# Turning finished softmax rows inside the last attention units of a hybrid attention and experts layer

### Which function is being tuned?

```python
def reference(...):                       # one layer, 512 tokens + 16 meta tokens, width 1024, float32
    hn = rms_norm(h, attn_norm[l])
    proj = jnp.matmul(hn, w_in[l])
    ...
    # 4 differential heads: w = softmax(q1 k1 + bias) - lam * softmax(q2 k2 + bias), out = w @ v
    a_out = diff_attention(dq[:, :, 0], dq[:, :, 1], dk[:, :, 0], dk[:, :, 1], dv, lam, rel_table, length)
    a_out = rms_norm(a_out, diff_norm[l]) * (1.0 - lambda_init)       # per head, 128 columns
    # 8 stick-breaking heads of 64 columns
    s_out = rms_norm(stick_breaking(heads(sq), heads(sk), heads(sv)), sb_norm[l])
    mixed = jnp.concatenate([a_out ..., s_out ...], axis=-1)          # 512 + 512 columns
    h = h + jnp.matmul(mixed, w_out[l])
    # 16 experts of 1024 -> 512 -> 1024, two per token
    h = h + hier_moe(rms_norm(h, ffn_norm[l]), w_group[l], w_router[l], w_gate[l], w_up[l], w_down[l])
    return rms_norm(h, final_norm)[:, N_META:]
```

### What does the change do?

Two new events stand in the list. "mturn" (turn, copy and rest of a tile's softmax rows) comes in the last two units for tiles 0 and 1, and after the last unit's turn for tile 2; only tile 3 is turned behind the list, after output projection 9. Output projection 8 is split around the turn of the last unit. "norm_mul" is VectorE's scaling of a finished tile's rows, which stood in norm_df; it now comes behind the scores of the unit after next. The order in which the banks are used follows.

```diff
@@ after_projection
-    uses = []
-    for kind in range(2):
-        t, w, turn = TT * kind, 2 * TT * kind, ("split", "turn")[kind]
-        uses += [(turn, t), (turn, t + 1), ("wout", w), (turn, t + 2), ("wout", w + 1), (turn, t + 3)]
-        uses += [("wout", w + i) for i in range(2, 2 * TT)]
-    return uses
-AFTER_PROJECTION = after_projection()
-BANK_USES = [use for use in AFTER_PROJECTION if use[0] != "split"]
+    last = 2 * TT - 1
+    uses = [("wout", w) for w in range(last)]
+    for i in range(TT):
+        uses += [("mturn", TT + i), ("wout", last + i)]
+    return uses + [("wout", w) for w in range(last + TT, 4 * TT)]
+BANK_USES = after_projection()
+IN_TAIL = BANK_USES.index(("wout", 2 * TT + 1))
@@ timeline
             events.append(("score", u))
+            if u > 1 and UNITS[u - 2][:2] == (False, DF_HEADS - 1):
+                events.append(("norm_mul", UNITS[u - 2][2]))
...
             if u > 0:
+                if u + 2 >= len(UNITS):
+                    events.append(("mturn", TT + 2 - (len(UNITS) - u)))
                 if not UNITS[u - 1][0] or u % 2 == 0:
                     events.append(("mix", u - 1))
                 if UNITS[u - 1][:2] == (False, DF_HEADS - 1):
                     events.append(("norm_df", UNITS[u - 1][2]))
-    events += [("turn", len(UNITS) - 1), ("mix", len(UNITS) - 1), ("norm_df", TT - 1)]
+    last = len(UNITS) - 1
+    events += [("wout", 2 * TT, 0), ("turn", last), ("norm_mul", TT - 2), ("wout", 2 * TT, 1),
+               ("mturn", 2 * TT - 2), ("mix", last), ("norm_df", TT - 1), ("norm_mul", TT - 1)]
@@ ScalarE
-            for t in range(TT):
-                mixed_copy(TT + t)
+            mixed_copy(2 * TT - 1)
             split_hi(HEAD_PIECES - 1)
@@ VectorE
-                elif ev[0] == "norm_df":
+                elif ev[0] == "norm_mul":
                     t = ev[1]
...
-            for kind, n in AFTER_PROJECTION[3 * TT:5 * TT]:
-                if kind == "turn":
+            for kind, n in BANK_USES[IN_TAIL:-TT]:
+                if kind == "mturn":
                     mixed_rest(n)
+                    split_lo(HEAD_PIECES - 1)
                 else:
                     add_wout(n)
-                if (kind, n) == ("turn", 2 * TT - 1):
-                    split_lo(HEAD_PIECES - 1)
@@ TensorE
-            for kind, n in AFTER_PROJECTION[3 * TT:]:
-                if kind == "turn":
+            for kind, n in BANK_USES[IN_TAIL:]:
+                if kind == "mturn":
                     mixed_turn(n)
                     continue
                 i = n - 2 * TT
```

More of the change, by code:

```diff
@@ L166, in timeline @@
         steps = steps_of_group(g + 1) if g < 3 else [
-            ("wout", n, s) for kind, n in AFTER_PROJECTION[:3 * TT] if kind == "wout" for s in range(2)]
+            ("wout", n, s) for n in range(2 * TT) for s in range(2)]
         first, last = UNITS_OF_GROUP[g], UNITS_OF_GROUP[g + 1]
@@ L992, in mixed_copy @@
                 act.wait_ge(mixed_ps, n - TT + 1)
-                act.activation(act_hi[:, 0:4, cols], bank_of("turn", n).rearrange("p (k c) -> p k c", k=4), ACT.Copy,
+                act.activation(act_hi[:, 0:4, cols], bank_of("mturn", n).rearrange("p (k c) -> p k c", k=4), ACT.Copy,
                                scale=gain_col[:, 0:1]).then_inc(mixed_hi, 1)
@@ L1009, in _ @@
                         empty(o)
-                elif ev[0] == "split_sb":
+                elif ev[0] in ("split_sb", "mturn"):
                     mixed_copy(ev[1])
                 elif ev[0] == "wout":
-                    if ev[2] == 0 and ev[1] % TT == 0:
+                    if ev[2] == 0 and ev[1] % TT == 0 and ev[1] < 2 * TT:
                         split_hi(IN_PIECES + ev[1] // TT + 1)
@@ L1021, in _ @@
                     inverse_root(norm_buf, norm_buf, norm_ps, HD, sb_root)
-                elif ev[0] == "norm_sums":
+                elif ev[0] in ("norm_sums", "norm_mul"):
                     continue
@@ L1352, in mixed_rest @@
                     return
-                dve.scalar_tensor_tensor(out=act_lo[:, 0:4, c], in0=bank_of("turn", n).rearrange("p (k c) -> p k c", k=4),
+                dve.scalar_tensor_tensor(out=act_lo[:, 0:4, c], in0=bank_of("mturn", n).rearrange("p (k c) -> p k c", k=4),
                                          scalar=gain_col[:, 0:1], in1=act_hi[:, 0:4, c].bitcast(F32), op0=ALU.mult,
@@ L1869, in wait_bank @@
                 before_kind, m = BANK_USES[at - 2]
-                pe.wait_ge(mixed_lo if before_kind == "turn" else h_ok, m + 1)
+                pe.wait_ge(mixed_lo if before_kind == "mturn" else h_ok, m + 1)
             def mixed_turn(n):
@@ L1876, in mixed_turn @@
                 pe.wait_ge(head_ok, t + 1)
-                wait_bank("turn", n)
+                wait_bank("mturn", n)
                 for k in range(4):
-                    last = pe.transpose(bank_of("turn", n)[:, P * k:P * k + P], rows[:, t, P * k:P * k + P],
+                    last = pe.transpose(bank_of("mturn", n)[:, P * k:P * k + P], rows[:, t, P * k:P * k + P],
                                         ident[:, :])
@@ L1899, in _ @@
             for ev in EVENTS:
-                if ev[0] in ("norm_sq", "norm_root", "split_sb", "norm_df") or ev[0] == "step" and ev[1] < 2:
+                if ev[0] in ("norm_sq", "norm_root", "split_sb", "norm_df", "norm_mul") or ev[0] == "step" and ev[1] < 2:
                     continue
@@ L1906, in _ @@
                 {"step": step, "score": score, "turn": turn, "mix": mix, "norm_sums": norm_sums,
-                 "wout": wout}[ev[0]](*ev[1:])
+                 "mturn": mixed_turn, "wout": wout}[ev[0]](*ev[1:])
             def turn_chunk(j):
```

### What did one profiled run look like?

One profiled execution on the slowest core, in us unless ns is written; L12 is line 12 of the kernel. 1 busy time (PEld: TensorE's weight loads), 2 busy tenths in 40 slices (PEclk: granted clock), 3 DMA queues, 4 the chain that ended last, 5 costly groups with the idle time before them and its releaser, 6 DMA issues.

```text
span 655.6 us, 10685 instructions
## 1 busy us (share of the span) xinstructions
PE 621.1 (95%) x3652; PEld 512.4 (78%) x3652; DVE 449.6 (69%) x630; ACT 420.8 (64%) x752; POOL 100.9 (15%) x151
## 2 busy tenths in 40 slices
PE   6999999999999988979988999999999999999994
PEld 6997886888778866758886888888888888888751
DVE  5443344353454555645576999999999999999946
ACT  6914544464565555645426788888888888888735
POOL 5212332121200000000116011111111100110044
PEclk9999999999999999989989999999999999999998
DMA  9972533102112030036638999999999999999347
GB/s 309 297 229 88 212 129 98 65 2 65 64 65 78 9 141 34 0 143 251 248 130 207 344 397 400 400 400 401 398 397 397 397 397 399 400 400 404 107 137 281
DMA packets 67574, 152.76 MB, mean 233 GB/s; under 512 B 3636, under 2 KB 15964, under 8 KB 67536
## 3 DMA queue, kind: packets, MB, share of 16 engines
q1 hardware_dynamic: 58544, 121.71, 51.3%
q0 software_dynamic: 8976, 30.54, 12.8%
q10 hardware_dynamic: 16, 0.00, 0.0%
HBM read 135.96 MB, written 17.62 MB: 234 GB/s over the span
## 4 chain that ended last, share of the span: by engine, by line
PE 83%; ACT 6%; DVE 6%; issue 3%; DMA 2%; DVEq 0%; POOLq 0%; POOL 0%; ACTq 0%
PE S L1670 13%; PE S L1672 13%; PE S L1671 13%; PE PJ L1670 9%; PE PJ L1672 8%; PE PJ L1671 8%; PE S L1809 3%; PE PJ L1977 2%; PE PO L1849 2%; PE PO L1853 2%; PE TX L1831 2%; PE S L1731 1%; ACT attn_buf L1052 1%; ACT w_hi L919 1%; PE S L2107 1%
## 5 line engine op out<-in xcount | busy, mean ns | idle before, releaser
L1670 PE MATMUL S<-w_hi,act_hi 128*128 128x512 f32 x384 | 152.4, 397 | 3.2 <-DVE act_lo L1554 1.1
L1672 PE MATMUL S<-w_hi,act_lo 128*128 128x512 f32 x384 | 149.7, 390 | 0.0
L1671 PE MATMUL S<-w_lo,act_hi 128*128 128x512 f32 x384 | 149.5, 389 | 0.0
L1576 DVE TENSOR_TENSOR w_lo<-raw,w_hi 128x1024 fp32r<-128x1024 f32 x90 | 108.7, 1222 | 7.4 <-ACT w_hi L1165 3.0
L1165 ACT ACTIVATE w_hi<-raw 128x1024 fp32r<-128x1024 f32 x90 | 95.4, 1060 | 19.0 <-PE S L1672 19.0
L1670 PEld LDWEIGHTS S<-w_hi,act_hi 128*128 128x128 f32 x384 | 72.2, 188 | 18.0 <-issue 2.0
L1670 PE MATMUL PJ<-w_hi,act_hi 128*128 128x256 f32 (+1 forms) x224 | 76.2, 340 | 9.2 <-DVE act_lo L1350 5.1
L1672 PEld LDWEIGHTS S<-w_hi,act_lo 128*128 128x128 f32 x384 | 72.1, 188 | 15.2
L1671 PEld LDWEIGHTS S<-w_lo,act_hi 128*128 128x128 f32 x384 | 72.2, 188 | 14.0
L1672 PE MATMUL PJ<-w_hi,act_lo 128*128 128x256 f32 (+1 forms) x224 | 70.8, 316 | 0.0
L1671 PE MATMUL PJ<-w_lo,act_hi 128*128 128x256 f32 (+1 forms) x224 | 70.7, 316 | 0.0
(11 more groups left out here) (267 smaller groups left out, 1068.0 us busy)
## 6 DMA issues: line engine op xcount, KB each, us to landing
raw<-in_w_down_dram SPq DMA_DIRECT2D x31, 1024.0 KB, 14.7
attn_buf<-in_w_gate_dram SPq DMA_DIRECT2D x16, 1024.0 KB, 14.7
raw<-in_w_in_dram SPq DMA_DIRECT2D x11, 1024.0 KB, 11.5
raw<-in_w_gate_dram SPq DMA_DIRECT2D x9, 1024.0 KB, 13.1
raw<-in_w_up_dram SPq DMA_DIRECT2D x9, 1024.0 KB, 12.8
attn_buf<-in_w_up_dram SPq DMA_DIRECT2D x8, 1024.0 KB, 14.3
v_buf<-in_w_up_dram SPq DMA_DIRECT2D x8, 1024.0 KB, 13.9
slot_rows<-rows POOLq DMA_DIRECT2D x15, 512.0 KB, 7.1
```

Of the source, the lines that this page charges most:

```text
L1576: dve.tensor_tensor(w_lo[:, b, :], raw_half(m, half), w_hi[:, b, :].bitcast(F32), ALU.subtract).then_inc(piece_lo, 1)
L1670: pe.matmul(dst, lh, rh, start=start, stop=False)
L1671: pe.matmul(dst, lh, rl, start=False, stop=False)
L1672: return pe.matmul(dst, ll, rh, start=False, stop=stop)
```

### How long did it take before?

| what | value |
|---|---|
| median of 3 runs | 655.83 us (654.16 to 655.87) |
| profiled execution, its own time | 657.26 us |
| span of the profile | 655.6 us |
| TensorE busy | 621.1 us, 95% of the span |
| VectorE busy | 449.6 us, 69% |
| ScalarE busy | 420.8 us, 64% |
| chain that ended last | PE 83%, ACT 6%, DVE 6%, issue 3%, DMA 2% |

### Faster or slower?

New time over old: 0.9919, so faster.

The kernel after takes 650.55 us median (649.41 to 651.48, 4 runs) against 655.58 us (654.16 to 655.87, 4 runs). The ratio is 0.9919, with a 95% interval of 0.9900 to 0.9938, so it is faster by about 5.3 us (0.0081 x 655.58). The forecast was 649.5 us, in a range of 647.6 to 652.2.

The account below looks back on a forecast made before the run. TensorE was taken to bound the kernel after the attention; 4.0 us of waits + 1.8 of lowered clock + 0.8 of scaling - 0.3 of new waits gave 6.3 us saved, so 649.5 us, range 647.6 to 652.2.

Parts of the forecast that it names:

- its idle time at the end of the softmax heads: TensorE before the late output projection: four kinds of wait, 4.0 us in all, would be taken off the path.
- The scaling behind the next scores: Softmax chain, last two units: VectorE's wait for head_r leaves the chain, perhaps 0.8 us more, an estimate.
- The lowered clock: Start of late output projection: after idle time, nine of twelve matmuls take 0.43 us, not 0.23; 1.8 us to gain.
- The new waits: Output projections: each bank is freed a turn or a mix later, costing at most some 0.3 us.
- the bulk weight loads feed the pace: Expert stage: if loads starting after the last mix set the pace, most gain is given back, about 654 us.
- the extra copies on ScalarE and rests on VectorE lengthen the softmax chain: Last units: chain grows beyond TensorE's gain, later loads leave first experts short, about 659 us; chance of slower 0.02.

### Why was the prediction right, and where its terms were off?

**The direction and the cause: right.** The forecast was that TensorE bounds the kernel after this point, and that its idle time at the end of the softmax heads is what the change takes away. Waits of 1.9 us for the first split rows, 1.3 us for turned weights, 0.4 us for a copy and 0.4 us for an add, 4.0 us together, stood between 271 and 298 us; after the change no wait of TensorE stands there, and it is busy for 8.00 of the 8 us from 284 to 292. From the routing's filling transposes to the end both traces take 328.3 us, so what was saved arrived at the end. The main cause of the 5.0 to 5.3 us is this filling: with the turns, splits and output projection 8 in the last units, but the row scaling left in its old place, the kernel took 650.36 us, as the full change does (650.55 us, against 655.58 before).

**The two parts of the filling.** With output projection 8 put back behind the last unit the kernel took 651.94 us: its place is worth 1.4 to 2.0 us, and 2.2 us of TensorE's waits appear without it. The other 3.3 to 3.6 us come with the early turns and splits (the row scaling, moved alone, gave at most 0.5), for then the late projections need not wait for a scaling, turn, copy and rest in a row. Each of these steps is as long as before (scaling and copy 0.69 us, rest 0.75 us); they only run beside matmuls.

**The scaling behind the next scores: counted twice.** It was put at 0.8 us beyond the waits. Moved alone it gave 656.42 us against 655.49 (ratio 0.9992 to 1.0023), so 0.5 us at most; left out of the full change it cost nothing that could be timed. The traces show 1.0 us in its favour alone and 0.65 us within the change, for one execution each. They also show why it could not come on top: TensorE's idle time in the stretch from 266 to 327 us was 4.05 us in all, and the change takes it to nothing. A shorter softmax chain can only shorten that same idle time. Moved alone, it took the waits for turned weights between 271 and 298 us from 1.3 us to 0.8 us and left the other three as they were.

**The lowered clock: mis-sized.** Nine matmuls at 0.43 us and not 0.23 were counted in full, 1.8 us of the 6.3 us forecast. The chain before has eight of the twelve at 0.40 to 0.43 us; the first is at 0.47, as the first matmul behind a wait is at full clock too. The twelve took 4.60 us, and the next twelve, at full clock, 3.01 us, so the drop was 1.6 us. The profiles bear the mechanism out: four traces in which TensorE waited 0.4, 0.8 and 1.9 us show a lowered clock behind these waits (0.50 from 290 to 292 us before), and filling those waits with transposes that yield nothing brought it to 1.00 and cut the stretch by 1.56 us. But that kernel took 655.71 us against 655.49, with at most 0.9 us in its interval. The Trainium skill, "TensorE: Matmul & The Clock Gate", section "Wait — 56ns, not 53.3ns?", has 426.7 ns from start to start for 512 columns at 1.2 GHz and 215.7 ns at 2.4 GHz. The rows here agree at the low level (0.43 us) and are a little longer at the high one (0.23 us). A saving read from one profiled execution, which took 657.26 us where the timed median is 655.49, was taken as that of every execution. Three profiles of the kernel before all have this drop, and why timed runs gain nothing from its absence is open.

**The restart behind each wait: left out.** The first matmul behind a wait is longer in the chain than in an unbroken stream: 0.47 us against 0.23 for 512 columns, and a mix behind a wait takes 0.28 us more. Six such waits stood between 271 and 298 us. TensorE's busy time in the stretch fell by 2.98 us (56.92 to 53.94) for the same 321 instructions; less the 1.6 us of the clock, that is 1.4 us for which the sum had no term.

**The sum: close, in part by luck.** The traces of the pair have 4.05 us of idle time, 1.6 us of lowered clock and 1.4 us of restarts, 7.0 us in the stretch, where 6.3 us were forecast and the medians give 5.0 to 5.3 us. The forecast had 0.8 us twice and lacked 1.4 us, and the clock's term, 1.8 us, gave at most 0.9 us when timed by itself. That these errors largely cancel is luck. The 5.4 us that the pair has without the drop are near the medians, which is arithmetic and not proof.

**The new waits: none of weight.** Up to 0.3 us was set aside for banks freed late. TensorE shows no such wait at all, and the weight loader 0.3 us.

**The two ways in which it could have failed.** One was that the bulk weight loads feed the pace. They wait for the last mix, which ends at 287.23 us and not 286.64, and their data flow from 288.8 us and not 288.2. Though they start 0.6 us later, the trace ends 7.8 us earlier, so their start did not set the end. TensorE still shows 20.00 busy of 20 us in the expert stage, at a DMA share of 1.03. The other was that the extra copies on ScalarE and rests on VectorE lengthen the softmax chain. They did not do so enough to matter: every piece of the chain from 267 to 300 us that has a length is TensorE's.

The Trainium skill, "Perfetto Trace Analysis", section "Optimization Strategies", advises to optimize the engines that block the critical path when the matmul engine is idle waiting for them. This case agrees in that the wait was the thing to remove (4.0 us), but no engine was made faster: the order was changed.

### What carries over to other kernels?

At the seam between two stages, list what the bounding engine waits for and what ready work lies behind the seam; half a projection (1.4 us) between two dependent steps covered a copy, a root and a scaling on other engines here. Put a dependent chain (scale, turn, copy, rest) one unit early and beside work that does not need it. Count the idle time first and once: what shortens a chain on another engine only shortens that same idle time. Add the longer first matmul behind each wait that goes (0.2 to 0.3 us here), count a lowered clock as a bonus with its own doubt, and check by the timed median how typical the profiled execution is before adding up what its trace shows.

### What did the runs show of the hardware that was not expected?

- In four of four traces with waits of 0.4, 0.8 and 1.9 us between 282 and 291 us, seven or eight matmuls of the next projection ran at 0.40 to 0.43 us and not 0.23; with waits of 0.4, 0.9 and 0.9 us (projection 8 behind the last unit) the clock stayed at 1.00.
- A drop behind the same wait can come in one execution and not in another: behind 1.6 us near 238 us the clock of 240 to 244 us was 0.66 in one profile of the kernel before and 1.00 in two.
- The first matmul behind a wait took 0.47 us in the chain against 0.23 in a stream, at full clock in both cases.
- Removing the drop near 290 us with filling transposes shortened the stretch by 1.56 us in the trace and the timed median by nothing (ratio 0.9987 to 1.0011). Over 23 timed runs of the kernel before, times went from 653.78 us at a mean clock of 0.996 to 658.32 us at 0.989; the slower ones have, on the whole, the lower clock.
- The kernel with only the row scaling moved had lower clocks (mean of 12 runs 0.9913) than the kernel before (mean of 23 runs 0.9928), and no gain from a stretch that its profile shows 1.0 us shorter. That the one explains the other was not tested.
